# The layer loop of a two-layer trunk becomes a hardware loop on four engines, and the first loads change queues

## The chip, the cores and the metric

One core of one Trainium2 chip. The metric is the device time of one execution in microseconds (us), lower is better; the outputs must match the reference. TensorE (PE), VectorE (DVE), ScalarE (ACT), GpSimd (POOL) and SyncE (SP) run their own instruction streams and meet at semaphores.

## The reference

A decoder trunk of two layers over 256 tokens of width 1024, all in float32. Each layer is

```
h = hybrid_mixer(x, ...)            # x @ w_in feeds four head groups; their outputs, concatenated, @ w_out
x = layer_norm(ALPHA * x + h, ...)
h = memory_cross_attention(x, mem, wq, wk, wv, wo)   # 4 heads of 256 into 256 memory tokens
x = layer_norm(ALPHA * x + h, ...)
h = grouped_moe(x, router_w, ...)   # 16 experts, top group of four, two experts in it
x = layer_norm(ALPHA * x + h, ...)
```

The four head groups are a gated spatial mixing over chunks of 128 tokens, a latent attention with a rotary key (8 heads, causal), a short gated convolution and a causal pooling over windows of 2 to 16. The weights of each layer are its own; the router is shared. The rotary part needs cos and sin of position times frequency, formed once.

## The kernel before

**Numbers in two parts.** Every float32 matmul that carries weight is done as three in the format fp32r: each operand is split into a high part (a cast) and a low part (the rest), and high x high, high x low and low x high are added up in PSUM (three, L1368 to L1372). So each weight is loaded into raw (six slots of 1 MB), cast by ScalarE into w_hi (hi, L545 to L554) and subtracted by VectorE into w_lo (lo, L814 to L822); in the expert stage a third slot pair, w_third_hi and w_third_lo, is used too. Activations are split the same way into x_hi and x_lo (x_high, x_low) and y_hi and y_lo.

**Units.** A layer takes 78 weight units: 8 of w_in (unit 0 is cq, 1 is ckv, 2 is v), 4 of the attention keys, 6 of w_out, 4 each of the value, query and output weights, and 48 of the experts. SP issues their loads in this order (load, L390 to L396). Load u waits until unit u - 6 is split (split_done), ScalarE waits for the load (raw_full) and for the slot that it writes (unit_used), VectorE for ScalarE (hi_done), TensorE for VectorE (split_done). All semaphores count up through the whole program, so each threshold is a multiple of l plus a constant: split(u, l) is l * UNITS + (u + 1 + RAW_SLOTS).

**Order.** The order of each engine's work is written out by hand, one block of code an engine, and jobs on the four PSUM banks (ring_jobs, L62) go round. In each block `for l in range(DEPTH)` is a Python loop: the two layers are written out one behind the other, every threshold is a constant, and every weight address too. The exception is SP's expert stage, which is a hardware loop already (`with sp.Fori(0, STEPS) as i`, L432): there the thresholds are formed in registers, and the address of a gate or a down weight is computed behind the wait.

**The start.** ScalarE issues four small inputs (L603 to L607): the positions, two rotary vectors of 128 elements and the router. SP issues x in two halves (L408) and then the weight units. POOL makes the constants, issues three constant loads (L466 to L468), waits for the third weight unit to land (L494) and issues the small loads of layer 0 and the memory tokens (load_small, L470 to L492). VectorE, when positions and vectors are in (pre_full, L935), forms the angles; ScalarE takes the sine (L618 to L621), casts the router (L623) and only then splits unit 0 (L633), then x (L634). VectorE counts x_ready up by two before x is in (L930); TensorE does not use that count for the first transposes of layer 0 but waits for start_full (L1414).

**The end of a layer.** The expert stage is a branch on a flag (fits): the usual side is written out, the other side holds hardware loops and is jumped over. Behind it comes the third layer norm: VectorE's layer_norm (L885) with a row sum of ScalarE (norm_stats) and a power of POOL (L513). Then the next layer: TensorE transposes x (L1421), ScalarE casts unit 0 and x_hi (L579), VectorE subtracts unit 0 and x_lo (L839), TensorE projects.

Of the kernel before, what the change touches and what calls it, by code (L numbers as in the profile page):

```python
# [10 lines left out]
I32 = mybir.dt.int32  # L11
# [4 lines left out]
P = 128  # L16
# [76 lines left out]
def hybrid_trunk_kernel(nc, x, mem, positions, w_in, gmlp_v_norm_g, gmlp_w_s, gmlp_b_s, mla_q_norm_g,  # L93
# [4 lines left out]
    DEPTH = w_in.shape[0]  # L98
    E = router_w.shape[1]
    T = SEQ // P  # L100
    DC = D // P
# [33 lines left out]
    def split(u, l):  # L135

        return l * UNITS + (u + 1 + RAW_SLOTS)

    with ExitStack() as ctx:
        def sb(name, shape, dt=F32):  # L140
            return ctx.enter_context(nc.sbuf_tensor(name, shape, dt))

        def sem(name):
            return ctx.enter_context(nc.semaphore(name))
# [23 lines left out]
        freq = sb("freq", [P, 2])  # L168
# [35 lines left out]
        def at(off, *shape):  # L204
            n = int(np.prod(shape))
            v = arena[:, off:off + n]
            if len(shape) == 2:
                v = v.rearrange("p (a b) -> p a b", a=shape[0])
            return v
# [51 lines left out]
        pos_i = at(3072, SEQ)  # L261
        rwraw = at(3328, DC, E)
# [19 lines left out]
        raw_full = [sem(f"raw_full{i}") for i in range(RAW_SLOTS)]  # L282
# [13 lines left out]
        start_full = sem("start_full")  # L296
        pre_full = sem("pre_full")
        rw_full = sem("rw_full")
# [8 lines left out]
        x_ready = sem("x_ready")  # L307
# [50 lines left out]
        def gate_unit(k):  # L358
            return U_MOE + (2 * k if k < 2 else 3 * k - 2)

        def up_unit(k):
            return U_MOE + (1 if k == 0 else 3 * k)

        def down_unit(k):
            return U_MOE + 3 * k + 5 if k < E - 2 else UNITS - E + k
# [22 lines left out]
        @block.sync  # L388
        def _(sp):
            def load(u, l, src, shape, i=0):  # L390

                sp.wait_ge(split_done, split(u, l) - RAW_SLOTS + i)
                sp.sem_inc(sp_passed, 1)
                n = int(np.prod(shape))
                dst = raw[:, u % RAW_SLOTS, 0:n].rearrange("p (a b) -> p a b", a=shape[0])
                sp.dma_start(dst, src).then_inc(raw_full[u % RAW_SLOTS], 16)  # L396

            def by_columns(w, c0, n):
                return w[:, c0:c0 + n].rearrange("(p c) n -> p c n", c=DC)

            def expert(l, e, what, u, i):
                if what == "d":
                    load(u, l, moe_w_down[l, e].rearrange("(c p) n -> p c n", p=P), (2, D), i)
                else:
                    w = moe_w_gate if what == "g" else moe_w_up
                    load(u, l, w[l, e].rearrange("(p c) n -> p c n", c=DC), (DC, FF), i)

            for t in range(T):  # L408
                sp.dma_start(X[:, t, :], x[0, t * P:(t + 1) * P, :]).then_inc(start_full, 16)
            for l in range(DEPTH):  # L410
                first = {"u": 0, "v": 256, "cq": 512, "ckv": 768, "b": 928, "c": 1184, "h": 1440, "d": 1696}
                for u, name in enumerate(IN_UNITS):
                    n = 160 if name == "ckv" else 256
                    load(u, l, by_columns(w_in[l], first[name], n), (DC, n))
                for i in range(K_EARLY):
                    load(K_UNITS[i], l, by_columns(xattn_wk[l], 256 * i, 256), (DC, 256))
                for i, (c0, n) in enumerate(OUT_CHUNKS):
                    src = w_out[l, c0 * P:(c0 + n) * P, :].rearrange("(c p) n -> p c n", p=P)
                    load(U_OUT + i, l, src, (n, D))
                for i in range(K_EARLY, 4):  # L420
                    load(K_UNITS[i], l, by_columns(xattn_wk[l], 256 * i, 256), (DC, 256))
                for i in range(4):
                    load(U_V + i, l, xattn_wv[l].rearrange("(p c) n -> p c n", c=DC)[:, 2 * i:2 * i + 2, :], (2, D))
                for i in range(4):
                    load(U_Q + i, l, by_columns(xattn_wq[l], 256 * i, 256), (DC, 256))
                for i in range(4):
                    src = xattn_wo[l, 2 * i * P:(2 * i + 2) * P, :].rearrange("(c p) n -> p c n", p=P)
                    load(U_O + i, l, src, (2, D))
                for k in range(2):
                    expert(l, k, "g", gate_unit(k), 0)  # L430
                    expert(l, k, "u", up_unit(k), 0)
                with sp.Fori(0, STEPS) as i:  # L432
                    for k in (2, 3):
                        expert(l, i * 2 + k, "g", gate_unit(k), i * 6)
                        expert(l, i * 2 + (k - 2), "d", down_unit(k - 2), i * 6)
                        expert(l, i * 2 + k, "u", up_unit(k), i * 6)
                for k in (E - 2, E - 1):
                    expert(l, k, "d", down_unit(k), 0)
            for t in range(T):
                sp.wait_ge(x_ready, T + 3 * T * DEPTH - T + t + 1)  # L440
                sp.dma_start(out[0, t * P:(t + 1) * P, :], X[:, t, :]).then_inc(stored, 16)
            sp.wait_ge(stored, 16 * T)
# [5 lines left out]
        def _(pool):  # L448
# [42 lines left out]
                        pool.dma_start(dst, src).then_inc(small_full, 16)  # L491
                pool.dma_start(mem_in, mem[0].rearrange("(t p) d -> p t d", p=P)).then_inc(mem_full, 16)  # L492

            pool.wait_ge(raw_full[2], 16)  # L494
            load_small(0)
            for l in range(DEPTH):

# [46 lines left out]
        def _(act):  # L544
# [55 lines left out]
                act.wait_ge(gelu_arg, l * 2 + (n + 1))  # L600
                nc.scalar.activation(th, gt, ACT.Tanh, scale=GELU_SCALE).then_inc(gelu_tanh, 1)

            with nc.allow_non_contiguous_dma(reason="small vectors, one element a partition"):  # L603
                act.dma_start(pos_i.bitcast(I32), positions[0].partition_broadcast(P)).then_inc(pre_full, 16)
                act.dma_start(freq[:, 0:1], rope_freq.rearrange("(p a) -> p a", a=1)).then_inc(pre_full, 16)
                act.dma_start(freq[:, 1:2], rope_sign.rearrange("(p a) -> p a", a=1)).then_inc(pre_full, 16)
            act.dma_start(rwraw, router_w.rearrange("(p c) e -> p c e", c=DC)).then_inc(rw_full, 16)  # L607

            def norm_stats(n, l):

                act.wait_ge(ln_sum, l * 3 + (n + 1))
                nc.scalar.activation(passed, X[:, 1, :], ACT.Copy, scale=-1.0 / D, accum_out=minus_mean[:])
                act.drain()
                nc.scalar.activation(passed, X[:, 1, :], ACT.Square, bias=minus_mean[:], accum_out=about_mean[:])
                act.drain().then_inc(ln_stats, 1)
# [9 lines left out]
            NORMAL = 2048  # L625
            size = {1: DC * 160, U_OUT + 4: D, U_OUT + 5: D}

            for l in range(DEPTH):
                def ahead(u):

                    hi(u + SPLIT_SLOTS, l, size.get(u + SPLIT_SLOTS, NORMAL))
# [181 lines left out]
        def _(dve):  # L813
# [113 lines left out]
                affine(1)  # L927


            dve.sem_inc(x_ready, T)  # L930
            dve.sem_inc(split_done, RAW_SLOTS)
            dve.sem_inc(dve_emptied, PRO)

# [29 lines left out]
            NORMAL = 2048  # L963
            size = {1: DC * 160, U_OUT + 4: D, U_OUT + 5: D}

            for l in range(DEPTH):
                def split_pair(i):

                    dve.wait_ge(misc_ready, misc_done(f"pv{i}", l))
                    src = bank(f"pv{i}")[:, 0:SEQ]  # L970
                    nc.vector.tensor_copy(y_hi[:, 2 + i, :], src)
                    dve.drain()
                    nc.vector.tensor_tensor(y_lo[:, 2 + i, :], src, y_hi[:, 2 + i, :].bitcast(F32), ALU.subtract)
                    dve.drain().then_inc(dve_emptied, 1)
                    dve.drain().then_inc(y_ready, 1)
# [378 lines left out]
        def _(pe):  # L1354
# [53 lines left out]
            def transpose_x(name, l, n):  # L1408

                for j in range(4):  # L1410
                    t, c0 = j // 2, 4 * (j % 2)
                    if name == "mt":
                        pe.wait_ge(mem_full, l * 16 + 16)
                    elif l == 0 and n == 0:  # L1414
                        pe.wait_ge(start_full, 16 * T)
                    else:
                        pe.wait_ge(x_ready, l * (3 * T) + (n * T + t + 1))
                    o = free(f"{name}{j}", l)
                    for c in range(4):
                        src = (mem_in if name == "mt" else X)[:, t, :].rearrange("p (q c) -> p c q", c=DC)[:, c0 + c, :]  # L1420
                        r = nc.tensor.transpose(o[:, c * P:(c + 1) * P], src, ident[:])  # L1421
                    r.then_inc(misc_ready, 1)
# [31 lines left out]
                           stop=True, skip_group_check=True)  # L1454
                r.then_inc(misc_ready, 1)

            for l in range(DEPTH):
                transpose_x("xa", l, 0)
                pe.wait_ge(dve_emptied, emptied("xa3", l))
                project("cq", 0, l)  # L1460
# [87 lines left out]
                for h in range(A_HEADS):  # L1548
                    for t in range(T):
                        c = (h // 2) * SEQ + t * CHUNK  # L1550
# [314 lines left out]
```

## Time and profile before

| | us |
|---|---|
| median of 3 executions | 932.44 (929.97 to 935.86) |
| profiled execution, its own time | 929.97 |
| profiled execution, from first to last instruction (span) | 928.2 |

The mean granted clock of TensorE is 0.929 of full speed. Busy time is 819.2 us for TensorE's matmuls, 634.4 for VectorE, 454.5 for ScalarE, 58.3 for POOL. All times of rows are counted from the start of the span. An arrow in brackets names the instruction whose end released the waiting one. SPq, ACTq, POOLq and DVEq are the engines' sequencers (a DMA issue, a drain), and SPq rows of a DMA give the time of the issue, not of the transfer.

### The profile page before, as it was taken

Reading aid. Unit: us, or ns where it says so; the run is one execution under the profiler, and the core shown is the slowest. Engines: PE = TensorE matmul, PEld = TensorE weight load, DVE = VectorE, ACT = ScalarE, POOL = GpSimd, SP = SyncE. Lnnn points to the kernel's source line nnn. Section 1 sums busy time; section 2 is a strip of 40 time slices with the busy share of each in tenths; the row PEclk is TensorE's granted clock in tenths of the full one; section 3 lists DMA queues with packets and bytes.
Section 4 is the critical chain, followed back from the end, with each engine's and each line's share of the span. In section 5 each row is a group of like instructions: output and inputs, shape, how many; then the busy total and the mean of one; then the engine's idle time right before and its main releaser. Section 6 shows DMA issues by size and latency. Waiting matters only on the chain.

```text
span 928.2 us, 13541 instructions
## 1 busy us (share of the span) xinstructions
PE 819.2 (88%) x5180; PEld 730.3 (79%) x5180; DVE 634.4 (68%) x935; ACT 454.5 (49%) x667; POOL 58.3 (6%) x92
## 2 busy tenths in 40 slices
PE   2999999999965999999769999999999479999993
PEld 2978788788854999899559788778977378989992
DVE  4563963845476798889658468556455759978985
ACT  3343433545432676767333343434543428767771
POOL 4300000100017000000010000001000110000000
PEclk8997999999976999999969989999999679999998
DMA  9951224754134699699544221457433308978931
GB/s 288 346 167 46 69 85 170 226 182 178 46 144 164 235 387 326 252 341 342 188 136 137 91 91 44 139 181 244 148 108 136 136 2 335 357 264 323 350 139 47
DMA packets 62531, 176.15 MB, mean 190 GB/s; under 512 B 3856, under 2 KB 37056, under 8 KB 53248
## 3 DMA queue, kind: packets, MB, share of 16 engines
q1 hardware_dynamic: 57856, 162.80, 49.9%
q0 software_dynamic: 4032, 12.24, 4.1%
q8 instruction: 44, 0.72, 0.3%
q10 hardware_dynamic: 576, 0.20, 0.1%
q14 instruction: 23, 0.19, 0.1%
HBM read 174.18 MB, written 1.05 MB: 189 GB/s over the span
## 4 chain that ended last, share of the span: by engine, by line
PE 79%; DVE 11%; issue 3%; DVEq 3%; ACT 2%; DMA 1%; POOL 0%; POOLq 0%; ACTq 0%
PE ring L1370 17%; PE ring L1371 16%; PE ring L1372 16%; PE quad L1370 5%; PE quad L1371 5%; PE quad L1372 5%; DVE w_lo L820 2%; PE ring L1623 2%; DVE x_lo L839 2%; PE ring L1506 1%; PE ring L1602 1%; PE quad L1717 1%; PE ring L1435 1%; PE ring L1434 1%; PE ring L1672 1%
## 5 line engine op out<-in xcount | busy, mean ns | idle before, releaser
L820 DVE TENSOR_TENSOR w_lo<-raw,w_hi 128x1024 fp32r<-128x1024 f32 (+1 forms) x244 | 283.8, 1207 | 123.7 <-ACT w_hi L554 120.8
L554 ACT CAST w_hi<-raw 128x1024 fp32r<-128x1024 f32 (+1 forms) x244 | 240.6, 1039 | 112.7 <-PE quad L1372 83.7
L1370 PE MATMUL ring<-x_hi,w_hi 128*128 128x256 f32 x480 | 144.9, 302 | 20.2 <-DVE x_lo L839 18.2
L1371 PE MATMUL ring<-x_lo,w_hi 128*128 128x256 f32 x480 | 142.5, 297 | 0.0
L1372 PE MATMUL ring<-x_hi,w_lo 128*128 128x256 f32 x480 | 142.2, 296 | 0.0
L1370 PEld LDWEIGHTS ring<-x_hi,w_hi 128*128 128x128 f32 x480 | 99.2, 207 | 25.1 <-DVE x_lo L839 19.9
L1371 PEld LDWEIGHTS ring<-x_lo,w_hi 128*128 128x128 f32 x480 | 99.1, 206 | 0.0
L1372 PEld LDWEIGHTS ring<-x_hi,w_lo 128*128 128x128 f32 x480 | 99.1, 206 | 0.0
L572 ACT ACTIVATE arena<-ring 128x512 f32<-128x512 f32 (+1 forms) x68 | 37.3, 566 | 124.5 <-PE ring L1372 100.3
L1370 PE MATMUL ring<-w_hi,x_hi 128*128 128x256 f32 x288 | 81.8, 284 | 2.8 <-DVE x_lo L1254 2.8
L1372 PE MATMUL ring<-w_hi,x_lo 128*128 128x256 f32 x288 | 81.5, 283 | 0.0
L1371 PE MATMUL ring<-w_lo,x_hi 128*128 128x256 f32 x288 | 81.4, 283 | 0.0
L820 DVE TENSOR_TENSOR w_third_lo<-raw,w_third_hi 128x1024 fp32r<-128x1024 f32 x64 | 75.4, 1220 | 0.5 <-ACT w_third_hi L554 0.5
L1370 PE MATMUL ring<-w_third_hi,x_hi 128*128 128x256 f32 x256 | 72.4, 283 | 2.1 <-DVE y_lo L1273 2.1
L554 ACT CAST w_third_hi<-raw 128x1024 fp32r<-128x1024 f32 x64 | 64.1, 1051 | 17.4 <-PE ring L1372 17.4
L1372 PE MATMUL ring<-w_third_hi,x_lo 128*128 128x256 f32 x256 | 71.9, 281 | 0.0
L1371 PE MATMUL ring<-w_third_lo,x_hi 128*128 128x256 f32 x256 | 71.8, 280 | 0.0
L1370 PEld LDWEIGHTS ring<-w_hi,x_hi 128*128 128x128 f32 x288 | 55.1, 191 | 3.2 <-DVE x_lo L1254 3.2
L1370 PE MATMUL quad<-w_hi,y_hi 128*128 128x512 f32 x144 | 57.2, 397 | 0.0
L1371 PE MATMUL quad<-w_lo,y_hi 128*128 128x512 f32 x144 | 56.2, 390 | 0.0
L1372 PE MATMUL quad<-w_hi,y_lo 128*128 128x512 f32 x144 | 56.0, 389 | 0.0
L1372 PEld LDWEIGHTS ring<-w_hi,x_lo 128*128 128x128 f32 x288 | 55.1, 191 | 0.0
(260 smaller groups left out, 1548.0 us busy)
## 6 DMA issues: line engine op xcount, KB each, us to landing
raw<-in_moe_w_gate SPq DMA_DIRECT2D x32, 1024.0 KB, 4.9
raw<-in_moe_w_up SPq DMA_DIRECT2D x32, 1024.0 KB, 5.4
raw<-in_moe_w_down SPq DMA_DIRECT2D x32, 1024.0 KB, 5.2
raw<-in_w_in SPq DMA_DIRECT2D x14, 1024.0 KB, 8.4
raw<-in_xattn_wk SPq DMA_DIRECT2D x8, 1024.0 KB, 5.7
raw<-in_w_out SPq DMA_DIRECT2D x8, 1024.0 KB, 4.9
raw<-in_xattn_wv SPq DMA_DIRECT2D x8, 1024.0 KB, 4.8
raw<-in_xattn_wq SPq DMA_DIRECT2D x8, 1024.0 KB, 5.7
```

What stands on the lines that cost most here:

```text
L554: nc.scalar.copy(unit_slot(u, 0, n)[:, s], raw[:, u % RAW_SLOTS, s]).then_inc(hi_done, 1)
L572: nc.scalar.activation(dst, src, ACT.Copy, scale=scale).then_inc(act_emptied, 1)
L820: last = nc.vector.tensor_tensor(unit_slot(u, 1, n)[:, s], raw[:, u % RAW_SLOTS, s], unit_slot(u, 0, n)[:, s].bitcast(F32), ALU.subtract)
L839: nc.vector.tensor_tensor(x_lo[s], bank(f"{name}{j}").rearrange("p (a b) -> p a b", a=4), x_hi[s].bitcast(F32), ALU.subtract).then_inc(dve ...
L1370: mm(out, a_hi, b_hi, start=first, stop=False)
L1371: mm(out, a_hi, b_lo, start=False, stop=False)
L1372: return mm(out, a_lo, b_hi, start=False, stop=last)
L1434: mm(d, qn[n0:n0 + 64, h // 2, q], kn[n0:n0 + 64, h // 2, k], start=True, stop=False)
L1435: r = mm(d, qr[r0:r0 + 32, h // 4, q], kr[r0:r0 + 32, k], start=False, stop=True)
L1506: r = mm(o[:, j * SEQ:(j + 1) * SEQ], wuq[c][:, (2 * n + j) * P:(2 * n + j + 1) * P], cn[:, c, :], start=c == 0, stop=c == 1)
L1602: r = mm(o[:, t * 256:(t + 1) * 256], qT[:, 2 * h + c, t * P:(t + 1) * P], kT[:, 2 * h + c, :], start=c == 0, stop=c == 1)
L1623: r = mm(o[:, c * SEQ:(c + 1) * SEQ], xv[:, m, 256 * h + 128 * c:256 * h + 128 * c + P], xprobsT[:, h % 2, 256 * m:256 * m + 256], start=m ...
```

## The change

The layer loop of SP, ScalarE, VectorE and TensorE becomes a hardware loop (Fori) with l in a register; POOL's stays written out. The four small inputs move from ScalarE's queue to SP's: three ahead of x, the router behind x. POOL's wait ahead of its small loads goes. ScalarE, and no longer VectorE, raises x_ready for the input, when x has landed, and TensorE waits for it in layer 0 as in layer 1.

```diff
+            with nc.allow_non_contiguous_dma(reason="small vectors, one element a partition"):
+                sp.dma_start(pos_i.bitcast(I32), positions[0].partition_broadcast(P)).then_inc(pre_full, 16)
+                sp.dma_start(freq[:, 0:1], rope_freq.rearrange("(p a) -> p a", a=1)).then_inc(pre_full, 16)
+                sp.dma_start(freq[:, 1:2], rope_sign.rearrange("(p a) -> p a", a=1)).then_inc(pre_full, 16)
             for t in range(T):
                 sp.dma_start(X[:, t, :], x[0, t * P:(t + 1) * P, :]).then_inc(start_full, 16)
-            for l in range(DEPTH):
+            sp.dma_start(rwraw, router_w.rearrange("(p c) e -> p c e", c=DC)).then_inc(rw_full, 16)
+
+            with sp.Fori(0, DEPTH) as l:
...
-            pool.wait_ge(raw_full[2], 16)
             load_small(0)
...
-            with nc.allow_non_contiguous_dma(reason="small vectors, one element a partition"):
-                act.dma_start(pos_i.bitcast(I32), positions[0].partition_broadcast(P)).then_inc(pre_full, 16)
-                act.dma_start(freq[:, 0:1], rope_freq.rearrange("(p a) -> p a", a=1)).then_inc(pre_full, 16)
-                act.dma_start(freq[:, 1:2], rope_sign.rearrange("(p a) -> p a", a=1)).then_inc(pre_full, 16)
-            act.dma_start(rwraw, router_w.rearrange("(p c) e -> p c e", c=DC)).then_inc(rw_full, 16)
-
+            act.wait_ge(start_full, 16 * T)
+            act.sem_inc(x_ready, T)
...
-            for l in range(DEPTH):
+            with act.Fori(0, DEPTH) as l:
...
-            dve.sem_inc(x_ready, T)
...
-            for l in range(DEPTH):
+            with dve.Fori(0, DEPTH) as l:
...
-                    elif l == 0 and n == 0:
-                        pe.wait_ge(start_full, 16 * T)
...
-            for l in range(DEPTH):
+            with pe.Fori(0, DEPTH) as l:
```

## Rows read from the trace of the kernel before

**Rows 1.** The page, parts 1 and 4: busy time; the chain by engine.

```profile
PE 819.2 (88%) x5180; PEld 730.3 (79%) x5180; DVE 634.4 (68%) x935; ACT 454.5 (49%) x667; POOL 58.3 (6%) x92
...
PE 79%; DVE 11%; issue 3%; DVEq 3%; ACT 2%; DMA 1%; POOL 0%; POOLq 0%; ACTq 0%
```

**Rows 2.** Timeline of TensorE in the expert stage: start, duration, instruction.

```profile
429.86 0.28 PE L1371 MATMUL ring<-w_lo,x_hi 128*128 128x256 f32 x1
429.98 0.28 PE L1372 MATMUL ring<-w_hi,x_lo 128*128 128x256 f32 x1
```

**Rows 3.** Stretches: length, busy time (instructions) of engines, clock, DMA share, GB/s.

```profile
312.00:458.00 146.00, 141.38 (x976) 130.84 (x976) 126.52 (x144) 101.25 (x129) 0.00 (x0) 1.00 0.89 321
```

**Rows 4.** Timeline of the start, all engines.

```profile
1.73 0.46 ACTq L606 DMA_DIRECT2D freq<-in_rope_sign  x1
1.80 26.11 SPq L396 DMA_DIRECT2D raw<-in_w_in  x8
...
4.63 0.54 POOL L468 DMA_DIRECT2D rb<-in_router_b  x1
...
14.51 1.99 ACT L554 CAST w_hi<-raw 128x1024 fp32r<-128x1024 f32 x2
...
17.45 0.74 POOL L491 DMA_DIRECT2D arena<-in_mla_w_uq  x1 [12.28 <-DMA raw<-in_w_in]
...
20.39 0.58 PE L1370 MATMUL ring<-x_hi,w_hi 128*128 128x256 f32 x1 [9.15 <-DVE x_lo L839]
```

**Rows 5.** The chain that ended last: its first transfer and its last layer norm.

```profile
1.73 6.88 DMA freq<-in_rope_sign
...
922.48 1.28 DVE X L909
```

**Rows 6.** DMA at the start: unit 0's landing; queues (packets, MB) 20:22, 22:24.

```profile
raw<-in_w_in SPq DMA_DIRECT2D x1, 1024.0 KB, 10.5
...
q0 software_dynamic: 12, 0.07, 10.6%
...
q0 software_dynamic: 106, 0.65, 83.8%
q1 hardware_dynamic: 107, 0.10, 16.0%
...
arena<-in_mla_w_uq POOLq DMA_DIRECT2D x1, 768.0 KB, 7.5
```

**Rows 7.** Timelines of VectorE and SP: splits and the loads that they release.

```profile
320.20 4.62 DVE L820 TENSOR_TENSOR w_lo<-raw,w_hi 128x1024 fp32r<-128x1024 f32 x4
325.07 0.38 SPq L396 DMA_DIRECT2D raw<-in_moe_w_down  x1
325.32 2.35 DVE L820 TENSOR_TENSOR w_third_lo<-raw,w_third_hi 128x1024 fp32r<-128x1024 f32 x2
327.83 0.33 SPq L396 DMA_DIRECT2D raw<-in_moe_w_up  x1
432.07 2.35 DVE L820 TENSOR_TENSOR w_third_lo<-raw,w_third_hi 128x1024 fp32r<-128x1024 f32 x2
434.52 18.06 SPq L396 DMA_DIRECT2D raw<-in_w_in  x6
```

**Rows 8.** The page, parts 3 and 6: instruction fetch; an expert load's landing.

```profile
q8 instruction: 44, 0.72, 0.3%
...
raw<-in_moe_w_gate SPq DMA_DIRECT2D x32, 1024.0 KB, 4.9
```

**Rows 9.** Timelines of TensorE and VectorE where layer 0 ends.

```profile
466.25 1.97 PE L1421 MATMUL ring<-ident,X 128*128 128x128 f32 x8 [6.59 <-DVEq L914]
...
469.78 1.28 DVE L912 SCALAR_TENSOR_TENSOR X<-X,lr,ln_w 128x1024 f32<-128x1024 f32 x1
471.20 3.06 DVE L820 TENSOR_TENSOR w_lo<-raw,w_hi 128x1024 fp32r<-128x1024 f32 x2
...
476.71 0.58 PE L1370 MATMUL ring<-x_hi,w_hi 128*128 128x256 f32 x1 [3.57 <-DVE x_lo L839]
```

## The prediction

> **What bounds the kernel now.** I read the page first, then the chain of waits, then the stretches. TensorE is busy 88% of the 928.2 us and holds 79% of the chain that ended last; VectorE holds 11%, and 3% is time in which nothing visible is waited for [rows 1]. Where TensorE streams, it is at its own pace: two 256-column matmuls start 0.12 us apart (429.86 and 429.98) [rows 2], and over a whole expert stage it is busy 141.38 of 146 us, VectorE 126.52, ScalarE 101.25 [rows 3]. So little is won or lost inside a long run of matmuls; time moves where TensorE stands still. Those places are the start (its first projection matmul is at 20.39 us) [rows 4], the layer norms, the router and the hops between small jobs of the mixer and the attention. Walking the chain of waits from its first link (the rotary sign vector's transfer at 1.73 us) to its last (the closing layer norm at 922.48 us) [rows 5] and counting each time it passes from one engine to another, I get 99 hops. About 300 waits a layer stand on each of ScalarE, VectorE and TensorE, so most of them are not on the chain.
>
> **The change, part by part.**
>
> *1. The start.* The four small inputs move from ScalarE's queue to the head of SP's, ahead of x and all weights, and POOL no longer holds its small loads until the third weight unit is in. Now: SP issues the first weight unit at 1.80 us, and ScalarE starts to split it (w_hi, L554) at 14.51 us, not because of the weights but because the rotary chain runs first: the sign vector lands at 8.6 us (issue 1.73 and 6.88 of transfer) and then VectorE and ScalarE work on it [rows 4, 5]. The unit itself landed at 1.80 + 10.5 = 12.3 us [rows 4, 6]. It has 2.2 us of slack and no more.
>
> After the change SP issues position, two vectors, two halves of x and the router before it. One such issue costs about 0.5 us (the sign vector: 0.46), so unit 0 goes out near 3.9 us instead of 1.80 [rows 4]. Alone that is nearly harmless, as the same bytes share the same engines either way: I let it land 0.4 us later, near 12.7. The second edit is what costs. POOL would issue its first small load when its last constant is out, at 4.63 + 0.54 = 5.2 us, instead of 17.45 [rows 4]. Its data begins about 4 us after issue (issue 17.45, the first 0.07 MB between 20 and 22 us), so near 9.4 us. And where both queues have work, POOL's gets nearly everything: between 22 and 24 us 0.65 MB against 0.10 MB, with 106 packets against 107 [rows 6]. The first load is 768 KB [rows 6], the next three are 512, 256 and 128 KB, 1.7 MB in all; at 0.65 MB in 2 us they take 5.2 us. SP's queue moves 0.26 MB in that time, which both together (0.75 MB in 2 us) would move in 0.7 us. So unit 0 is held up by 5.2 - 0.7 = 4.5 us and lands at 17.2 us. The split starts at about 17.3 instead of 14.51, and everything behind it (w_lo, x_lo, TensorE at 20.39) is as much later: **+2.8 us**. Bounds: if POOL's traffic does not hurt, the split starts with the landing at 12.3, -2.2 us; if POOL's loads of four-byte elements slow the queue too, +5. The later units have more room: unit 2 is wanted only after the first projection, some 8 us behind the first matmul. The rotary vectors can only come earlier and then wait. That x_ready is now raised by ScalarE when x has landed, instead of by VectorE at once, replaces the old wait of TensorE for x and costs nothing: ScalarE is idle until the sine. The small loads come earlier for nothing: the chain holds no transfer but the first of [rows 5].
>
> *2. Register work.* Inside the loops l is a register, so every wait that counts with l needs a threshold formed in a register, and every weight load an address. SP shows the price, as it already has such a loop over the experts. A load with a constant wait and address is issued 0.10 us after the split that frees its slot (432.07 + 2.35 = 434.42, issue 434.52). A load in the loop is issued 0.16 us after it (325.32 + 2.35 = 327.67, issue 327.83), and one whose address is computed behind the wait 0.25 us after it (320.20 + 4.62 = 324.82, issue 325.07) [rows 7]. So a register operand costs 0.06 us and an address sum 0.15 us when they stand exposed. On SP all of it is hidden: a load lands 4.9 us after issue [rows 8] and is issued some five units ahead; if that cover went, 78 loads a layer at 0.15 would be 12 us a layer. On the compute engines the trace shows no such wait. The threshold is formed ahead of the wait, so an engine that waits long or still has work in its queue hides it. In a run of matmuls it is hidden whole. What is exposed is the second of two waits in a row, and a wait just behind a drain on VectorE. Bounds: nothing, if all 99 hops hide it, and 99 x 0.15 = 14.9 us if each pays an address sum. I take the plain register operand at each hop, 99 x 0.06 = **+6 us**; it is nearer to the row of a threshold without a product, and it lets off the off-chain waits.
>
> *3. The jump back.* At the end of layer 0 each of four engines jumps to the head of a long body. TensorE has 6.59 us of waiting there (transposes at 466.25); ScalarE is some us ahead of its next needed cast. VectorE has none: its layer norm ends at 469.78 + 1.28 = 471.06, it starts the first split of the next layer at 471.20 (3.06 us) and goes on to x_lo, and TensorE's first projection (476.71) waits for that [rows 9]. So VectorE's jump lies on the chain at full length. The instruction streams are fetched by DMA in blocks (queue 8: 44 packets, 0.72 MB, 16 KB each) [rows 8]; a jump far back wants its block anew. No row shows how long that takes. The nearest is a transfer of a weight unit, 4.9 us from issue to landing [rows 8]; it is 64 times as large as such a block, so it is an upper end. Bounds 0 and 5 us, taken in the middle, **+2.5 us**. What is late next is lo(0), then x_lo, then TensorE. The Trainium skill (Runtime: NRT & Kernel Launch, Instruction fetch mechanics) says that a taken branch whose target lies outside the fetched window forces a fetch before execution goes on, and that this is why kernels prefer full unrolling; by it the jump has a stall of its own. Another page of it (Advanced Engine Details and Errata, Control Flow Timing) gives about 108 ns for a compare-and-branch; by that price alone this term would be 0.1 us and the sum 2.4 us smaller.
>
> *Sum.* 2.8 + 6 + 2.5 = +11.3 us. The profiled execution took 929.97 us, so 941.3 on its basis. It was the fastest of the three shown; on the median of 932.44 the sum is **943.7 us**. A measurement of this kernel tells about 1% from no change, 9.3 us: above 941.8 is slower.
>
> **The rivals.**
> A, the forecast: 943.7, its own range 938 to 950.
> B, the compute engines expose what SP exposes behind its waits: 0.15 us a hop, 14.9 + 2.8 + 2.5 = 20.2, so 952.6 us. For it: many small jobs wait for two semaphores in a row. Against it: the address sum of SP comes behind the wait, a threshold ahead of it.
> C, the register work is hidden and the jump finds its code: the start alone, 932.44 + 2.8 = 935.2. For it: TensorE is the chain for 79%, and its stream has slack behind it.
> D, the other side: not slower. The place is the start, the mechanism the order of SP's queue: the rotary vectors come first, ScalarE finishes the sine earlier, and the first split starts when unit 0 lands. It decides if unit 0 lands before 14.51 us. Then up to 14.51 - 12.3 = 2.2 us are gained, and with parts 2 and 3 hidden the time is 932.44 - 2.2 = 930.2. Against it: 0.65 MB of POOL's for each 0.10 MB of SP's [rows 6].
>
> **How the numbers follow.** A 0.48, B 0.20, C 0.20, D 0.08, 0.04 for what none names. The range takes in C and most of B and leaves out D's lower part and the far ends: low 932; high 932.44 + 5 + 5 + 14.9 = 957.3, so 957. Slower by over 1%: three quarters of A (0.36), all of B (0.20), 0.02 of the rest, 0.58. Within 1%: 0.40. Faster by over 1%: 0.02, as no case gains 9.3 us.
>
> **What would show it.** Right: w_hi of L554 first starts near 17 us, with a wait for the transfer of in_w_in ahead of it, and POOL's queue carries most bytes from about 9 us on; VectorE idle for 2 to 3 us before its first L820 of layer 1, with no releaser; TensorE's idle time in the mixer and attention stretches longer by tenths of a us in many places, the expert stages the same within 1 us; SP's issues in layer stretches 0.2 us and more behind the splits. Wrong: the first split at or before 14.5 us; expert stages longer by several us, which would mean that register work is not hidden behind long operations; a wait for a weight transfer in the middle of a layer, which would mean that SP's slower issue does matter.

## The result, and the profile after

The changed kernel takes 947.66 us (median of 4 runs, 944.9 to 949.61), the kernel before 934.15 us (4 runs). The ratio is 1.0155, 95% interval 1.0129 to 1.0183: 12 to 17 us slower. The profiled execution of the changed kernel has a span of 948.1 us and is at the upper end of its runs, while that of the kernel before, 928.2, was its fastest. So the 19.9 us between the two traces are more than the 13.5 between the medians, and a shift that is summed over a whole span of one pair of traces is uncertain by some 3 to 5 us.

The page of the changed kernel: busy time and part 4, as [rows 1].

```profile
PE 824.2 (87%) x5180; PEld 733.4 (77%) x5180; DVE 634.9 (67%) x935; ACT 455.7 (48%) x668; POOL 57.9 (6%) x92
...
PE 78%; DVE 9%; issue 5%; DVEq 3%; ACT 2%; DMA 2%; POOL 0%; SPq 0%; POOLq 0%; ACTq 0%
```

The work is the same but for one ScalarE instruction more (668 for 667); what grew in the chain is "issue", time in which nothing visible is waited for, from 3% to 5%, and DMA from 1% to 2%.

Timeline of the start of the changed kernel, all engines, as [rows 4].

```profile
0.81 0.40 SPq L409 DMA_DIRECT2D arena<-in_positions  x1
...
2.19 0.91 SPq L413 DMA_DIRECT2D X<-in_x  x2
...
4.02 28.07 SPq L396 DMA_DIRECT2D raw<-in_w_in  x7
...
5.16 0.74 POOL L497 DMA_DIRECT2D arena<-in_mla_w_uq  x1
...
18.95 1.28 ACT L559 ACT_TABLE_LOAD   x1 [6.04 <-DMA raw<-in_w_in]
20.24 1.99 ACT L559 CAST w_hi<-raw 128x1024 fp32r<-128x1024 f32 x2
```

Unit 0 is issued at 4.02 and takes 14.8 us to land, at 18.86. ScalarE is ready 6 us before. Then comes what the kernel before doesn't have there: a load of ScalarE's function table, 1.28 us, with the weight waiting. The first projection matmul is at 26.64 instead of 20.39. In the kernel before the second table load comes later, ahead of the first tanh, where VectorE has other work (timeline of the kernel before):

```profile
42.60 1.28 ACT L601 ACT_TABLE_LOAD   x1
```

That load is gone in the changed kernel. It has three table loads in all, the kernel before two; the hidden one at 42.60 has become one in front of the first split and one at the second.

DMA of the changed kernel, queues from 10 to 12 us (packets, MB, share of 16 engines), to set beside the stretch of [rows 6].

```profile
q0 software_dynamic: 111, 0.66, 85.7%
q1 hardware_dynamic: 103, 0.11, 16.9%
```

POOL's queue (q0) now takes at 10 us what it took at 22 us before: equal packets, six times the bytes. The Trainium skill (DMA: Bandwidth & Descriptors, Queues, rings and completion order) says that each DMA engine goes round its queues packet by packet; the trace agrees, 111 packets against 103, and the bytes then go by the size of a packet.

Timelines of ScalarE, VectorE and TensorE where layer 0 ends in the changed kernel, as [rows 9].

```profile
479.92 1.28 ACT L559 ACT_TABLE_LOAD   x1 [2.95 <-issue]
481.04 1.28 DVE L913 SCALAR_TENSOR_TENSOR X<-X,lr,ln_w 128x1024 f32<-128x1024 f32 x1
...
485.48 2.36 DVE L821 TENSOR_TENSOR w_lo<-raw,w_hi 128x1024 fp32r<-128x1024 f32 x2 [3.15 <-issue]
...
490.45 0.58 PE L1370 MATMUL ring<-x_hi,w_hi 128*128 128x256 f32 x1 [6.05 <-DVE x_lo L840]
```

VectorE's layer norm ends at 482.33 and its next instruction starts at 485.48: 3.15 us with no releaser, where there were 0.14. What VectorE's sequencer does in that gap (instructions of the loop's line; duration three times, then the start):

```profile
L966 DVEq COMPARE_BRANCH  x1: 73/73/73, 482.5 to 482.5; - x1
L966 DVEq FUSED_REGOPS  x1: 63/63/63, 485.4 to 485.4; - x1
```

The branch itself takes 0.07 us; from its end at 482.60 to the next instruction at 485.37 there is nothing for 2.77 us. From the layer norm's end to the projection it is 8.12 us, before 476.71 - 471.06 = 5.65, so 2.47 more. ScalarE stands 2.95 us at its own jump and then loads the table again, both while VectorE is still in the layer norm.

VectorE's idle time of over 0.15 us with no releaser, over the whole span, changed kernel (us in total, times, longest). In the kernel before, the same view has 16 such gaps in all.

```profile
DVE w_lo L821 <- issue: 5.1, 11, 3.2
DVE arena L1268 <- issue: 5.1, 28, 0.2
DVE srec L879 <- issue: 2.2, 12, 0.2
```

Here there are 95. The sums overstate the loss: a gap of 0.19 us counts in full, though 0.11 of it was there before, and the 28 of L1268 stand in the expert stages. Where these gaps come from is what the experiments below look for.

The expert stage from 312 to 458 us of the changed kernel (length, busy time of PE, PEld, DVE, ACT, POOL, clock, DMA share, GB/s), as [rows 3].

```profile
312.00:458.00 146.00, 142.55 (x1012) 133.36 (x1012) 125.38 (x145) 103.01 (x132) 0.00 (x0) 1.00 0.84 309
```

It runs as densely as before, although each of its waits has a register threshold too. From the first to the last expert matmul of a layer it is 155.32 and 155.33 us, before 155.19 and 155.21.

### The profile page after: what moved, and what is told of

Same layout as the page of the kernel before. It is cut to its first block, busy times and chain, and to the rows that moved or that the text cites. A ratio compares the mean times of both kernels' runs of the same rounds, so it can differ in the third digit from the quotient of the medians.

```text
span 948.1 us, 14740 instructions
## 1 busy us (share of the span) xinstructions
PE 824.2 (87%) x5180; PEld 733.4 (77%) x5180; DVE 634.9 (67%) x935; ACT 455.7 (48%) x668; POOL 57.9 (6%) x92
## 4 chain that ended last, share of the span: by engine, by line
PE 78%; DVE 9%; issue 5%; DVEq 3%; ACT 2%; DMA 2%; POOL 0%; SPq 0%; POOLq 0%; ACTq 0%
PE ring L1370 16%; PE ring L1372 16%; PE ring L1371 16%; PE quad L1370 5%; PE quad L1371 5%; PE quad L1372 5%; PE ring L1621 2%; PE ring L1433 2%; DMA raw<-in_w_in 2%; PE ring L1504 2%; PE ring L1432 1%; PE ring L1600 1%; PE quad L1715 1%; DVE x_lo L840 1%; PE ring L1670 1%
## 5 line engine op out<-in xcount | busy, mean ns | idle before, releaser
L559 ACT CAST w_third_hi<-raw 128x1024 fp32r<-128x1024 f32 x64 | 64.1, 1050 | 17.2 <-PE ring L1372 17.2
```

The costliest lines, as they stand in the source:

```text
L559: nc.scalar.copy(unit_slot(u, 0, n)[:, s], raw[:, u % RAW_SLOTS, s]).then_inc(hi_done, 1)
```

## The experiments

Twelve kernels in three sets; each set is compared with runs of the kernel before on its own chip (medians 933.42, 932.92 and 932.72). Ratios have their 95% interval behind them. A median alone can be off by 2 to 3 us; the ratio with its interval is the surer figure where the two differ.

**1. The start alone.** The layers are written out as before, and all of the start's edits are made: the small inputs on SP as in the next experiment, and

```diff
-            pool.wait_ge(raw_full[2], 16)
+            act.wait_ge(start_full, 16 * T)
+            act.sem_inc(x_ready, T)
-            dve.sem_inc(x_ready, T)
```

> All edits of the start, the layers written out as before. Theory 1 (three terms add up: start, register work, jump): the start is late by what the weights' landing costs, the first projection near 25 us instead of 20.39, total +4 to +5 us over the kernel before; the table load of ScalarE ahead of its first split, seen in the changed kernel, is absent. Theory 2 (the loops make all of the loss, the start's delay is made up later in the layer): total within 1 us of before. Theory 3 (the start makes nearly all of it): +10 us or more.

Measured: 940.5 us, 1.0072 (1.0043 to 1.0101). Unit 0 lands at 18.88, the first projection is at 24.78.

```profile
3.70 25.37 SPq L396 DMA_DIRECT2D raw<-in_w_in  x6
5.15 0.74 POOL L496 DMA_DIRECT2D arena<-in_mla_w_uq  x1
...
18.90 1.99 ACT L558 CAST w_hi<-raw 128x1024 fp32r<-128x1024 f32 x2 [6.03 <-DMA raw<-in_w_in]
```

(Timeline of the start of this kernel.) The split starts with the landing, 4.4 us later than before and not 2.8, and there is no table load ahead of it: that belongs to the loop. In the time it is 6.7 us by the ratio (4.0 to 9.4), 7.1 by the medians. That rules out theories 2 and 3; theory 1's 4 to 5 us lie at the low end of the interval.

**2. The inputs on SP alone, POOL's wait kept.** The three vectors go ahead of x, the router behind it.

```diff
+                sp.dma_start(pos_i.bitcast(I32), positions[0].partition_broadcast(P)).then_inc(pre_full, 16)
...
+            sp.dma_start(rwraw, router_w.rearrange("(p c) e -> p c e", c=DC)).then_inc(rw_full, 16)
...
-                act.dma_start(pos_i.bitcast(I32), positions[0].partition_broadcast(P)).then_inc(pre_full, 16)
...
-            act.dma_start(rwraw, router_w.rearrange("(p c) e -> p c e", c=DC)).then_inc(rw_full, 16)
```

> Only the four small inputs on SP's queue, POOL still waits for the third weight unit, layers written out. Theory 1: unit 0 lands near 13 us and the split starts then, as the sine is done by 12.6 us; -1 to -1.5 us against before. Theory 2 (SP's later issue, not POOL's traffic, delays unit 0): split near 17 us, +2.5 us.

Measured: 933.54 us, 0.9991 (0.9963 to 1.0020). Timeline of its start:

```profile
3.70 24.40 SPq L396 DMA_DIRECT2D raw<-in_w_in  x8
...
12.62 1.99 ACT L559 CAST w_hi<-raw 128x1024 fp32r<-128x1024 f32 x2 [0.17 <-DMA raw<-in_w_in]
...
18.50 0.58 PE L1370 MATMUL ring<-x_hi,w_hi 128*128 128x256 f32 x1 [5.64 <-DVE x_lo L839]
```

Unit 0 is issued 1.9 us later and lands at 12.60, only 0.25 us later than before. The rotary chain is done sooner, and TensorE starts 1.9 us sooner (18.50 for 20.39). The gain of rival D is real at the start. Whether the time keeps it can't be told: the interval goes from -3.5 to +1.9 us.

**3. POOL's wait taken away, inputs as before.**

```diff
-            pool.wait_ge(raw_full[2], 16)
```

> Only POOL's wait taken away, inputs stay on ScalarE's queue, layers written out. Theory 1 (POOL's transfers crowd out unit 0): unit 0 lands at 16 to 18 us instead of 12.3, +2 to +4 us. Theory 2: no difference within 1 us.

Measured: 935.76 us, 1.0015 (0.9985 to 1.0045). Unit 0 lands at 16.53 (timeline of its start):

```profile
1.80 26.98 SPq L396 DMA_DIRECT2D raw<-in_w_in  x6
...
16.55 1.99 ACT L553 CAST w_hi<-raw 128x1024 fp32r<-128x1024 f32 x2 [1.42 <-DMA raw<-in_w_in]
```

POOL's early loads alone cost unit 0 4.2 us (16.53 for 12.35) of which 2.0 reach the split. In the time it is between -1.4 and +4.2 us, so the 2 to 4 that I expected are neither shown nor excluded. Each edit alone does little at the split, both together do 4.4 at the split and 6.3 at the landing (18.88 for 12.60 with the inputs moved): issued later, the unit has less of itself through before POOL's data begins.

**4. The four loops alone, start as before.**

```diff
-            for l in range(DEPTH):
+            with sp.Fori(0, DEPTH) as l:
...
-            for l in range(DEPTH):
+            with act.Fori(0, DEPTH) as l:
...
```

The same stands on VectorE and TensorE, and x_ready is raised by ScalarE.

> The four loops with the start as before, except that ScalarE raises x_ready when x has landed (the loop of TensorE needs it). Theory 1: register work about 5 us, the jump 2 to 3 us, the table load in front of ScalarE's first split 1.3 us (in layer 0 it is on the chain): +8 to +9 us. Theory 3 (the start makes nearly all): +2 us or less.

Measured: 943.47 us, 1.0109 (1.0077 to 1.0141), so 10.1 us (7.2 to 13.2 by the ratio). Theory 3 is out; theory 1's 8 to 9 us lie in the interval. Table load at 14.42, right ahead of the first split, and again at 477.42; VectorE at the jump:

```profile
478.50 1.28 DVE L915 SCALAR_TENSOR_TENSOR X<-X,lr,ln_w 128x1024 f32<-128x1024 f32 x1
483.06 2.36 DVE L823 TENSOR_TENSOR w_lo<-raw,w_hi 128x1024 fp32r<-128x1024 f32 x2 [3.28 <-issue]
```

**5 to 8. One loop at a time.** Each has Fori on one engine; those of ScalarE, VectorE and TensorE also have x_ready raised by ScalarE.

```diff
-            for l in range(DEPTH):
+            with act.Fori(0, DEPTH) as l:
```

> Only ScalarE's layers in a loop, start as before (ScalarE raises x_ready). Theory 1 (each engine pays where it is on the chain): the table load at the loop's head in layer 0, 1.3 us, and small steps at its hops, +1.5 to +3 us; its jump of about 3 us and the second table load are hidden in the layer norm. Theory 2 (ScalarE's jump is not hidden): +4 us or more.

> Only VectorE's layers in a loop, start as before. Theory 1: the jump 2.3 us on the chain between the layers, plus register work at its many waits behind drains, +4 to +6 us; the largest of the four. Theory 2 (VectorE's register work is hidden as well): +2.5 us, the jump alone.

> Only TensorE's layers in a loop, start as before. Theory 1: its jump is hidden behind the layer norm and its thresholds behind matmuls, +0.5 to +2 us. Theory 2 (the small jobs of TensorE pay for each threshold): +4 us or more, spread over mixer and attention, none in the expert stage.

> Only SP's layers in a loop. Theory 1: loads issued 0.15 to 0.3 us later, all hidden, within 0.5 us of before, except at the start, where unit 0 may land up to 0.5 us later and has 2.2 us of slack. Theory 2 (SP's address work delays weights that are waited for): +2 us or more.

| loop on | median us | ratio | VectorE's gap where layer 0 ends, us |
|---|---|---|---|
| ScalarE | 938.15 | 1.0043 (1.0017 to 1.0070) | 0.14 |
| VectorE | 940.86 | 1.0088 (1.0057 to 1.0118) | 3.15 |
| TensorE | 938.77 | 1.0064 (1.0038 to 1.0089) | 0.14 |
| SyncE | 933.00 | 1.0001 (0.9979 to 1.0023) | 0.14 |

Timelines where layer 0 ends: first the kernel with VectorE's loop, then the one with ScalarE's.

```profile
473.83 1.29 DVE L915 SCALAR_TENSOR_TENSOR X<-X,lr,ln_w 128x1024 f32<-128x1024 f32 x1
478.27 2.36 DVE L823 TENSOR_TENSOR w_lo<-raw,w_hi 128x1024 fp32r<-128x1024 f32 x2 [3.15 <-issue]
```

```profile
473.75 1.28 ACT L554 ACT_TABLE_LOAD   x1 [2.94 <-issue]
474.79 1.29 DVE L915 SCALAR_TENSOR_TENSOR X<-X,lr,ln_w 128x1024 f32<-128x1024 f32 x1
475.05 1.99 ACT L554 CAST w_hi<-raw 128x1024 fp32r<-128x1024 f32 x2
...
476.22 3.06 DVE L823 TENSOR_TENSOR w_lo<-raw,w_hi 128x1024 fp32r<-128x1024 f32 x2
```

VectorE's jump is on the path. ScalarE's, as long, is over before VectorE wants the cast: the split starts 0.14 us behind the layer norm as before. SyncE's loop, with 78 loads a layer behind register thresholds and computed addresses, costs nothing. TensorE's costs 5.9 us, more than its own rows account for (below). The four add up to 19 and cost 10 together: they overlap, and each median carries its error. My expectations for single engines were low: VectorE's 7.9 us (5.3 to 11.0) were to be 4 to 6, TensorE's lie in theory 2's range and not in theory 1's, and ScalarE's 5.2 (by the ratio 4.0, 1.6 to 6.5) were to be 1.5 to 3, which the interval still allows. That VectorE's is the largest came as expected.

**9. Registers without a jump.** Layers written out, but on ScalarE, VectorE and TensorE l is a register:

```diff
-            for l in range(DEPTH):
+            l0 = dve.value_load(zero_i[0:1, 0:1], min_val=0, max_val=1)
+            for layer in range(DEPTH):
+                l = l0 + layer
```

> The kernel before, with x_ready raised by ScalarE and with the layers still written out, but ScalarE, VectorE and TensorE take l from a register (a zero read from memory, plus the layer's number), so that every wait that counts with l has its threshold in a register. No jump back, and no body that starts with an unknown sine table. Theory R (register work is a cost of its own, my +6 us): 5 to 9 us over the kernel before, no idle time of 3 us on VectorE behind the third layer norm of layer 0, no table load at the head of the layer, and the offset grows step by step through the mixer and attention stretches of both layers, while the expert stages keep their length. Rival J (the loops cost their jump and table load only): within 2 us of before, and the first split of layer 1 within 0.2 us of the layer norm's end as before. If it is 10 us or more, register work alone is as much as all loops, and the jump was covered.

Measured: 940.54 us, 1.0098 (1.0065 to 1.0131): 7.8 us by the medians, 9.1 by the ratio (6.1 to 12.2); theory R, with 0.9 us of it at the start, where the registers are read (first projection at 21.25 for 20.39). The clock is no rival here: over all runs its mean is 0.9275, of the kernel before 0.9286. There is neither a jump at the layers' boundary nor a table load at the head of a layer. "issue" has 5% of the chain, as in the changed kernel and in the one with VectorE's loop alone; with ScalarE's, TensorE's or SyncE's loop alone it has 3%, as before. VectorE's gaps in the attention, first the kernel before, then this one:

```profile
228.49 0.17 DVE L1162 RECIPROCAL srec<-ssum 128x2 f32<-128x2 f32 x1
228.74 0.62 DVE L1165 TENSOR_SCALAR arena<-arena,srec 128x256 f32<-128x256 f32 x2
229.47 0.17 DVE L1162 RECIPROCAL srec<-ssum 128x2 f32<-128x2 f32 x1
```

```profile
234.36 0.17 DVE L1172 RECIPROCAL srec<-ssum 128x2 f32<-128x2 f32 x1 [0.19 <-issue]
234.61 0.61 DVE L1175 TENSOR_SCALAR arena<-arena,srec 128x256 f32<-128x256 f32 x2
235.42 0.17 DVE L1172 RECIPROCAL srec<-ssum 128x2 f32<-128x2 f32 x1 [0.19 <-issue]
```

Where an instruction with a wait follows at once on the one before it, the gap is 0.11 us with a constant and 0.19 with a register: from one reciprocal to the next it is 1.06 instead of 0.98 us. In the gap stands an instruction of VectorE's sequencer that forms the threshold, and the kernel before has none there:

```profile
L1171 DVEq ALU_OP  x4: 40/40/40, 234.3 to 237.4; - x4
```

Matching all instructions of the two traces one by one, 91 back-to-back gaps of VectorE grow by 0.08 us, 59 of them in the mixer and attention stretches, and 13 starts of TensorE that wait for VectorE come 0.12 instead of 0.04 us after it. Six more of TensorE's starts, of projections that wait for x_lo, come 0.21 to 0.26 instead of 0.04 us after it. A projection waits three times in a row (x_lo, the unit's split, a free bank), and where x_lo comes last the thresholds of the other two waits are formed behind it. So it is in the changed kernel too, ahead of the projection at 490.45:

```profile
L1387 PEldq FUSED_REGOPS  x1: 37/37/37, 490.3 to 490.3; - x1
L1362 PEldq ALU_OP  x1: 32/32/32, 490.4 to 490.4; - x1
```

Where VectorE really waits for ScalarE (127 places) its start comes 0.02 us after the release in both; where ScalarE waits for TensorE it is 0.02 us with a register, and with a constant 0.02 at 123 places and 0.08 at 74. Timeline of VectorE where layer 0 ends, in this kernel:

```profile
478.22 1.28 DVE L920 SCALAR_TENSOR_TENSOR X<-X,lr,ln_w 128x1024 f32<-128x1024 f32 x1
479.73 2.97 DVE L828 TENSOR_TENSOR w_lo<-raw,w_hi 128x1024 fp32r<-128x1024 f32 x2 [0.22 <-issue]
```

The layer norm's end (479.50) is followed by the split within 0.23 us: the 3 us belong to the jump. 59 x 0.08 + 9 x 0.08 (TensorE's outside the experts) = 5.4 us are visible places on or near the path, and the six projections add 6 x 0.18 = 1.1. That all of them are on the path isn't shown.

**10. A control for it.** Two loops of one trip each on every engine, one behind the other, so that l is a constant and the thresholds are too:

```diff
-            for l in range(DEPTH):
+            for once in range(DEPTH):
+              with dve.Fori(once, once + 1) as l:
```

> Control: four hardware loops of one trip each for layer 0 and again for layer 1, so that the body is compiled as a loop body, but l is a constant and each loop is left at its end. Queues of the start as before. Theory R (registers) and theory J (the jump back over a long body) both say: no register threshold, no jump far back, so within 2 us of before but for a table load of 1.3 us at the head of a body where the compiler no longer knows ScalarE's table. A rival K, that it is the loop construct itself (its barriers and checks) that costs, says 5 us or more.

Measured: 935.88 us (12 runs), 1.0026 (0.9996 to 1.0056). Of VectorE's back-to-back gaps, matched with the kernel before, none grows by 0.08 us. It has a table load ahead of the first split, as its start shows:

```profile
14.47 1.28 ACT L555 ACT_TABLE_LOAD   x1
15.77 1.99 ACT L555 CAST w_hi<-raw 128x1024 fp32r<-128x1024 f32 x2
```

So of its 3.2 us (2.4 by the ratio, -0.4 to 5.2), 1.3 are the table load, and the rest is within the error. The loop as a construct costs little. The same branch is in it, but not taken: VectorE's COMPARE_BRANCH at 475.59 takes 0.06 us and the next instruction follows 0.04 us behind it, where the taken branch of the changed kernel has 2.77. Ahead of layer 1's split it has no table load: there ScalarE comes from layer 0 with the set that the body wants. From this control to the kernel with registers are 4.7 us by the medians and 6.7 by the ratios, 6.0 and 8.0 with the table load taken off.

**11. The changed kernel with POOL's wait put back.**

```diff
+            pool.wait_ge(raw_full[2], 16)
             load_small(0)
```

> The changed kernel with one line put back: POOL waits for the third weight unit before its small loads. Theory: POOL's early loads hold up unit 0, so with the wait back unit 0 lands near 14 us instead of 18.9 (it is issued at 4.0), the split starts near 15.5 with its table load ahead of it, TensorE's first projection is near 22 us instead of 26.6, and the time is 3 to 5 us under the changed kernel, 8 to 10 over before. Rival: the place on SP's queue alone delays unit 0 (issued at 4.0), then it lands after 16 us and the gain is below 2 us.

Measured: 943.15 us, 1.0116 (1.0082 to 1.0150). Timeline of ScalarE at the start, then of VectorE at the jump:

```profile
12.68 1.28 ACT L560 ACT_TABLE_LOAD   x1 [0.27 <-DMA raw<-in_w_in]
13.98 1.99 ACT L560 CAST w_hi<-raw 128x1024 fp32r<-128x1024 f32 x2
```

```profile
477.06 1.28 DVE L914 SCALAR_TENSOR_TENSOR X<-X,lr,ln_w 128x1024 f32<-128x1024 f32 x1
481.77 2.36 DVE L822 TENSOR_TENSOR w_lo<-raw,w_hi 128x1024 fp32r<-128x1024 f32 x2 [3.43 <-issue]
```

Unit 0, issued at 4.02 as in the changed kernel, lands at 12.60 instead of 18.86. One line is worth 6.3 us of landing and 6.6 us at the first projection (20.04 for 26.64), more than I gave it, and the start is then no later than before. In all it is 4.5 us by the medians, 3.6 by the ratios. What stays, some 10.5 us, is the loops.

**12. And the table loaded early.** A tanh on one column behind the sine, so that the set is known where the loop begins:

```diff
+            nc.scalar.activation(minus_mean[:], freq[:, 0:1], ACT.Tanh)
+            act.drain()
```

> The kernel with POOL's wait back, and besides a dummy tanh on ScalarE behind the sine, ahead of the router's cast, so that the table load is made while ScalarE waits for unit 0 and none is needed at the head of the loop's body. Theory: 1.3 us earlier at the first split than with the wait alone, none of the table loads at 19 and at 480 us; 1 to 1.5 us under it in all, 7 to 9 us over before. Rival: the table load at the start is hidden by the landing of unit 0 when POOL waits, then there is no difference above 0.5 us. What is left over before is then the register work and VectorE's jump.

Measured: 942.71 us, 1.0117 (1.0086 to 1.0149): no difference. Timeline of ScalarE, start and boundary:

```profile
12.14 1.28 ACT L624 ACT_TABLE_LOAD   x1
...
13.96 1.99 ACT L560 CAST w_hi<-raw 128x1024 fp32r<-128x1024 f32 x2
...
473.55 1.99 ACT L560 CAST w_hi<-raw 128x1024 fp32r<-128x1024 f32 x2 [2.94 <-issue]
```

There is no load at the head of the body in either trip. The load moved ahead by 0.5 us only (the sine's own set is in use until 12.0), the tanh and the router's cast then came behind it (13.43 and 13.70) where the cast had been done before unit 0 landed, so the split came at the same time. At the boundary ScalarE's 1.3 us had VectorE's jump over them. The rival's number held; I had expected 1 to 1.5 us. No kernel of the twelve is faster than the kernel before by more than its error.

## Why the prediction was right, and where it was off

**Time and sign.** Forecast 943.7, slower; measured 947.66, within case A's own range. Terms against runs:

| term | forecast us | measured us |
|---|---|---|
| start | +2.8 | +4.4 at the split and at the first projection; in the time 6.7 (4.0 to 9.4) alone, 3.6 to 4.5 by putting POOL's wait back |
| register work | +6 | 7.8 to 9.1 against before, 4.7 to 8.0 against the control |
| jump | +2.5 | +2.5 at the boundary, +2.3 with VectorE's loop alone |
| table load | not named | 1.3 at the start, 0 at the boundary |

The sum is nearer than its terms: the start was put too low, the table load was left out, and the terms as measured one by one against the kernel before add up to more than the 13.5 to 14.5 us of the whole.

**The start: right mechanism, wrong size.** The trade between the queues was as [rows 6] showed it. The term was too small in one step: "I let it land 0.4 us later, near 12.7" was right for the later issue alone (12.60), and 4.5 us for POOL's loads right for POOL alone (4.2), but the two don't add. A unit issued 2.2 us later has less through when POOL's data begins, and lost 6.3. Unit 0 landed at 18.9 and not at 17.2. What I missed altogether is the table load. The body of ScalarE's loop can be entered with the sine's set or with the one of the layer before, and then a load stands at its head, in both trips (changed kernel, experiments 4, 5 and 11). With the tanh's set loaded on both ways in there is none (experiment 12). The Trainium skill (ScalarE activation tables: per-element evaluation and per-set limits, Table sets in the compiler and the runtime) says that the loads are placed block by block; the traces agree, as the load at 42.60 has moved to the head of the body. The same page of the Trainium skill (What a function is on this engine) prices one at 1283 ns; the trace agrees, 1.28 us.

**Register work: right size, wrong place.** I priced 99 hops between engines at 0.06. Most hops don't pay: VectorE waiting for ScalarE and ScalarE waiting for TensorE have the threshold ready (0.02 us from release to start). TensorE waiting for VectorE pays at 19 places, 0.08 us at 13 and 0.17 to 0.21 at the six where other waits stand behind the last one. Most of what pays are instructions of VectorE whose wait is already met and that follow at once on another or on a drain, 0.08 us each. I had named both places ("the second of two waits in a row, and a wait just behind a drain on VectorE") and then counted hops. The count of places, 59, 9 and 6, and their prices come out near the same sum by luck. B, 0.15 a hop, is out: apart from those six and two of VectorE's, no start behind a release came later by that much.

**The jump: right.** VectorE's stall was on the path at full length, 3.15 us, of which 2.5 net, as the first split then has its cast ready and is not stretched (2.36 for 3.06). That it is on the path was reasoned; that the middle of 0 to 5 came so near is luck. ScalarE's, 2.95, is hidden. By the Trainium skill (Runtime: NRT & Kernel Launch, Instruction fetch mechanics) such a jump forces a fetch; the trace agrees, as one packet of instructions is fetched in VectorE's gap (DMA of the changed kernel from 482 to 486 us):

```profile
q14 instruction: 1, 0.01, 0.7%
```

The packet starts at 483.56 and takes 0.43 us, so the transfer is a small part of the 3.15; what fills the rest no row shows. The kernel before fetches no instructions within 5 us of this place. Over the whole span queue 8 has 48 packets for 44, but that is not VectorE's jump: with VectorE's loop alone it has 44. By the Trainium skill (Advanced Engine Details and Errata, Control Flow Timing) a compare-and-branch takes about 108 ns; the branch in the trace has 0.07 us and 2.77 us of nothing behind it.

**The covers: right.** SP's loads behind registers cost nothing (933.00). No weight wait appeared in a layer. The expert stages gained no more than tenths; from the second to the third layer norm's end it is 201.97 instead of 200.58 us in layer 0 and 200.42 instead of 198.03 in layer 1, nearly all of it in the router.

**D** had its 1.9 us at the start, but POOL's early loads, which I held against it, took them. Without those loads (experiment 2) the ratio can't tell a gain of 1.9 us from none.

**What stays open.** TensorE's loop alone cost 5.9 us (3.5 to 8.3). Its rows show 13 x 0.08 and 6 x 0.18, 2.1 us in all, and a hidden jump. Its runs also had a lower clock, 0.924 on average against 0.928 of the kernel before; whether the rest is that is not shown. Nor is it shown whether gains at the start are kept to the end: the 1.9 us of experiment 2, and 1.7 from 4 to 11 (the first projection at 20.04 for 21.77, with 1.0116 for 1.0109), are smaller than the errors of these ratios. An earlier start does move the clock: windows from 80 to 100 us, kernel before, then experiment 2.

```profile
80.00:100.00 20.00, 20.00 (x118) 16.72 (x118) 12.10 (x32) 7.34 (x22) 0.00 (x0) 0.83 0.31 106
```

```profile
80.00:100.00 20.00, 20.00 (x102) 17.39 (x103) 12.05 (x32) 7.50 (x22) 0.00 (x0) 0.69 0.32 106
```

The granted clock is 0.69 instead of 0.83 of 2.4 GHz, and TensorE, busy throughout in both, gets through 102 matmuls instead of 118: in experiment 2 projection matmuls at 95 us start 0.21 us apart, at the 1.2 GHz level, where before they reach 0.12 us apart. But this window gives no reason to think that the gain is lost: over the whole span the clock is 0.929 in both traces, and over all runs 0.9274 against 0.9275.

## What to carry to other kernels

In this kernel a hardware loop instead of a written-out one cost 0.08 us at each wait that VectorE reached without having to wait, up to 0.2 where several waits stand in a row on TensorE, and some 3 us at the jump on VectorE and ScalarE, whose bodies are long. Count back-to-back instructions with waits on the engine that feeds the bottleneck, not hops, and look which engine has no slack at the jump. Ahead of a loop look for state that the compiler knew in straight code, such as ScalarE's table. At the start, what keeps a second queue quiet until the first weights are in was worth more than the place in the first queue: 6.3 us against 0.3 of landing.

## What of the hardware was not expected

Two delays of one transfer that are small alone (0.25 and 4.2 us) made 6.5 together. The gap at the jump back is 3.13 to 3.43 us on VectorE and 2.94 to 3.13 on ScalarE in every kernel that has it, while the same branch, not taken, is followed within 0.04 us. A register threshold costs nothing where VectorE waits for ScalarE or ScalarE for TensorE, but 0.08 to 0.21 us at 19 starts of TensorE behind VectorE. And a start 1.9 us earlier moves the stretches in which TensorE is granted the lower clock, 0.69 for 0.83 from 80 to 100 us, without changing its mean over the span (0.929).
